# Decoder trunk on eight cores: each feed-forward layer as one program of the five engines, and a new order of work inside attention

**Trace summary.** The page is one execution under the profiler, slowest core; times in us unless marked ns, Lnnn a source line. Parts: engine busy times, 40 slices in busy tenths (PEclk is TensorE's granted clock), DMA queues, the critical chain, the costliest instruction groups (busy, mean ns, idle before and its releaser), DMA issues. The chain is left out here.

```text
span 2886.8 us, 66779 instructions; the slowest of 8 cores (2862.6 to 2886.8 us)
## 1 busy us (share of the span) xinstructions
PE 2181.0 (76%) x26240; PEld 1166.2 (40%) x26240; DVE 1615.5 (56%) x2267; ACT 1188.1 (41%) x1936; POOL 1085.4 (38%) x1053
## 2 busy tenths in 40 slices
PE   2378888888888364697949792889987399749974
PEld 0155655556555221243424341445544144314432
DVE  5355666666554166775178615456654577147825
ACT  2155665666555122343124311466654344104510
POOL 0345666666665233243054304011121144144413
PEclk7699999999999577798979896789977599879987
DMA  5321222221121240353324335111000144334432
GB/s 173 53 39 36 56 42 42 56 42 35 36 42 22 57 154 0 48 77 57 61 43 78 61 61 67 30 31 16 16 15 1 25 67 70 61 86 76 77 60 79
DMA packets 84532, 154.97 MB, mean 54 GB/s; under 512 B 33760, under 2 KB 35040, under 8 KB 82688
## 3 DMA queue, kind: packets, MB, share of 16 engines
q0 software_dynamic: 52480, 109.86, 23.3%
q1 hardware_dynamic: 31744, 40.84, 4.3%
HBM read 244.77 MB, written 15.73 MB: 90 GB/s over the span
## 5 line engine op out<-in xcount | busy, mean ns | idle before, releaser
L1227 PE MATMUL pp<-arena 128*128 128x512 bf16 x2816 | 618.6, 382 | 127.0 <-DMA arena<-w_up 127.0
L1227 PEld LDWEIGHTS pp<-arena 128*128 128x128 bf16 x2816 | 275.1, 98 | 470.1 <-issue 140.6
L1305 PE MATMUL pp<-arena 128*128 128x512 bf16 x1408 | 318.4, 387 | 62.1 <-PEq L97 62.1
L1214 POOL TENSOR_TENSOR arena<-arena 128x1024 bf16<-128x1024 f32 x88 | 207.4, 2357 | 360.5 <-DVE arena L1260 180.5
L1239 ACT ACTIVATE arena<-pp,par_sb 128x1024 f32<-128x1024 f32 x176 | 211.9, 1204 | 288.8 <-PE pp L1227 284.2
L1249 DVE SCALAR_TENSOR_TENSOR arena<-pp,par_sb,arena 128x1023 f32<-128x1023 f32 x176 | 225.6, 1282 | 126.7 <-ACT arena L1239 117.5
L1251 DVE SCALAR_TENSOR_TENSOR arena<-pp,par_sb,arena 128x1022 f32<-128x1022 f32 x176 | 225.5, 1281 | 18.4
L1305 PEld LDWEIGHTS pp<-arena 128*128 128x128 bf16 x1408 | 139.9, 100 | 236.8 <-issue 77.2
L798 ACT ACTIVATE arena<-pp 128x1536 bf16<-128x1536 f32 (+1 forms) x160 | 204.8, 1280 | 69.0 <-PE pp L622 56.3
L1328 DVE COPY arena<-pp 128x512 f32<-128x512 f32 x64 | 44.3, 692 | 328.2 <-PE pp L1305 328.2
L488 PE MATMUL pp<-arena 128*128 128x512 bf16 x768 | 201.1, 407 | 31.2 <-DVE arena L860 20.9
(11 more groups left out here) (225 smaller groups left out, 4704.6 us busy)
## 6 DMA issues: line engine op xcount, KB each, us to landing
arena<-w_up POOLq DMA_DIRECT2D x176, 256.0 KB, 4.5
arena<-w_rkv POOLq DMA_DIRECT2D x32, 768.0 KB, 7.2
arena<-w_down POOLq DMA_DIRECT2D x32, 704.0 KB, 6.3
arena<-x SPq DMA_DIRECT2D x8, 2048.0 KB, 22.5
arena<-w_q POOLq DMA_DIRECT2D x32, 256.0 KB, 4.4
y<-arena SPq DMA_DIRECT2D x32, 256.0 KB, 2.1
arena<-zs SPq DMA_DIRECT2D x4, 1024.0 KB, 25.4
hs<-arena SPq DMA_DIRECT2D x3, 1026.0 KB, 5.8
```

The lines of the kernel that those rows point to most:

```text
L1214: e.tensor_tensor(G[:, i, :], ga[i % 2], cv[n % 4], ALU.mult).then_inc(g_G, 1)
L1227: ins = e.matmul(k.bank((n % 4) * 2 + g), wup[N % NW][:, kk, :], hT[:, kk, 1 + tg * 512: 1 + (tg + 1) * 512], start=kk == 0, stop=kk == 7)
L1305: ins = e.matmul(k.bank((oc % 2) * 2 + g), wdn[oc % 2][:, kk, :], G[:, kk, g * 512:(g + 1) * 512], start=kk == 0, stop=kk == 21)
```

**Starting point.**

| what | before |
|---|---|
| time, median of 3 runs | 2942.86 us (2895.64, 2942.86, 3053.51) |
| profiled execution: time, span of its slowest core | 2888.31 us, 2886.8 us |
| PE, DVE, ACT, POOL busy | 2181.0, 1615.5, 1188.1, 1085.4 us |
| mean granted TensorE clock, that core | 0.866 |
| up matmuls (2,816 of 128x512, two layers) | 618.6 us |
| down matmuls (1,408) | 318.4 us |

**Reference program.**

```python
def rms_norm(x, g):
    xf = x.astype(jnp.float32)
    y = xf * lax.rsqrt(jnp.mean(xf * xf, axis=-1, keepdims=True) + RMS_EPS)
    return (y * g.astype(jnp.float32)).astype(x.dtype)
def conv_ffn(x, w_up, conv_w, conv_b, w_down):
    h = x @ w_up                                  # 1024 -> 5632
    h = lax.conv_general_dilated(h, conv_w[:, None, :], window_strides=(1,),
        padding=[(CONV_WIDTH - 1, 0)], feature_group_count=c) + conv_b   # 3 taps, causal
    a, u = jnp.split(h, 2, axis=-1)
    return (jax.nn.gelu(a, approximate=True) * u) @ w_down               # 2816 -> 1024
def reference(...):
    for l in range(DEPTH):                        # DEPTH = 2
        h = rms_norm(x, norm_g[l, 0])
        h = rwkv7_time_mix(h, ...) if l < 1 else swa_sink_attention(h, k_sh, v_sh, ...)
        x = x + rms_norm(h, norm_g[l, 1])
        h = conv_ffn(rms_norm(x, norm_g[l, 2]), w_up[l], conv_w[l], conv_b[l], w_down[l])
        x = x + rms_norm(h, norm_g[l, 3])
        if l == 0: k_sh, v_sh = shared_kv(x, kv_g, w_kv)
```

**Change tried.** The five programs of a feed-forward layer become one. The pre-norm is done for one half at a time, the second half's during the first half's down product. Its sum of squares uses matmuls with one column, followed by a power on GpSimd and a matmul that spreads the result, where before were all-ones matmuls of 512 columns, a square root on ScalarE and a reciprocal on VectorE. The post-norm of the first half (scaling on VectorE, residual sum on GpSimd) is woven into the second half's up blocks; GpSimd makes the residual sum in both halves, in place of the multiply by the reciprocal. Gelu works in place, so the product reads and frees two of the four `cv` buffers; the up product has three pairs of PSUM banks, before four. The down product rotates over six banks, and its first block is split at the 19th of 22 inputs. Both layers' halves prefetch: six blocks of `w_up` ahead, two of `w_down` during up, six of the second half's `w_up` during the first down.

In attention, runs of eight multiplies on VectorE are cut in two runs of four in neighbouring units, eight squares on ScalarE in four pairs; a unit's output (two units back) is put ahead of the maximum of the current unit on VectorE; the output transposes, two output products, some query products and the output norm move to later or earlier units.

The old functions are printed above; of the diff this is the core.

```diff
 def ffn(k, l):
     d = k.d
-    prenorm(k, 4 * l + 2, OFF_W, 1 if l == 0 else 2)
...
+    k.wreset(OFF_H)
+    A = lambda n, dt: k.walloc(n, dt)
+    h = A(8 * 1024, BF16).rearrange("p (c t) -> p c t", c=8)
+    G = A(22 * 1024, BF16).rearrange("p (k t) -> p k t", k=22)
...
+    wdn = [A(22 * 128, BF16).rearrange("p (k f) -> p k f", k=22) for _ in range(2)]
+    NW, PF = 8, 6
+    wup = [A(8 * 128, BF16).rearrange("p (k f) -> p k f", k=8) for _ in range(NW)]
+    o = A(8 * 1024, F32).rearrange("p (c t) -> p c t", c=8)
...
+    OFF_C = k.wtop
+    cv = [A(1024, F32) for _ in range(4)]
+    k.wreset(OFF_C)
+    sq = [A(8 * 512, BF16).rearrange("p (c t) -> p c t", c=8) for _ in range(2)]
...
-    for hf in range(2):
-        k.wreset(TOP)
-        ffn_up(k, l, hf, G, halo, wdn, cw, cb)
-        k.wreset(TOP)
-        ffn_down(k, l, hf, G, wdn)
...
-    wup = [k.walloc(8 * 128, BF16).rearrange("p (k f) -> p k f", k=8) for _ in range(NW)]
-    cv = [k.walloc(1024, F32) for _ in range(4)]
-    ga = [k.walloc(1024, F32) for _ in range(2)]
+    xs = lambda c, hf, g: k.xT[:, c, (2 * hf + g) * 512:(2 * hf + g + 1) * 512]
+    gs = [slice(0, 512), slice(512, 1024)]
+    pair = lambda n: k.ps[:, (n % 3) * 1024:(n % 3 + 1) * 1024]
...
     def pe(e, w):
+        def up(hf, n):
+            N = base(hf) + n
             w.wait_ge(d_wup[N % NW], 16 * (N // NW + 1))
-            if N >= 4:
-                w.wait_ge(v_cv, N - 3)
+            w.wait_ge(v_nm, NM0 + 8 * (norm(PRE[hf], 1) + 1))
+            if n < 3:
+                w.wait_ge(v_do, 2 * down(hf, 0))
+                w.wait_ge(v_cv, base(hf))
+            else:
+                w.wait_ge(v_cv, N - 2)
             for g in range(2):
-                tg = hf * 2 + g
                 for kk in range(8):
-                    ins = e.matmul(k.bank((n % 4) * 2 + g), wup[N % NW][:, kk, :], hT[:, kk, 1 + tg * 512: 1 + (tg + 1) * 512],
-                                   start=kk == 0, stop=kk == 7)
+                    ins = e.matmul(k.bank((n % 3) * 2 + g), wup[N % NW][:, kk, :], h[:, kk, gs[g]], start=kk == 0, stop=kk == 7)
             ins.then_inc(p_up, 1)
+        def down_block(hf, oc, g, lo=0, hi=22):
+            m = down(hf, oc)
+            q = 2 * m + g
+            w.wait_ge(d_wdn[m % 2], 16 * (m // 2 + 1))
+            if lo == 0:
+                w.wait_ge(v_cv, base(hf) + 42 + min(oc, 2))
+                if 2 * oc + g >= 6:
+                    w.wait_ge(v_do, q - 5)
+            for kk in range(lo, hi):
+                w.wait_ge(g_G, 22 * (2 * l + hf) + kk + 1)
+                ins = e.matmul(k.bank((2 * oc + g + 4) % 6), wdn[m % 2][:, kk, :], G[:, kk, gs[g]], start=kk == 0, stop=kk == 21)
+            if hi == 22:
+                ins.then_inc(p_dn, 1)
+        def stat(stage, g):
+            Q = norm(stage, g)
+            if stage < 2:
+                w.wait_ge(a_ns, 8 * (4 * l + 2 * stage + g + 1))
+            else:
+                w.wait_ge(a_os, 16 * (2 * l + stage - 2) + 15 + g)
+            w.wait_ge(v_ne, Q)
+            for tb in range(4):
+                for c in range(8):
+                    ins = e.matmul(k.bank(6, tb, tb + 1), sq[g][:, c, tb * 128:(tb + 1) * 128], k.onesb[:, 0:1], start=c == 0, stop=c == 7)
+            ins.then_inc(p_ns, 1)
+        def spread(stage, g):
+            Q = norm(stage, g)
+            w.wait_ge(g_np, Q + 1)
+            w.wait_ge(v_nm, NM0 + 8 * Q)
+            for tb in range(4):
+                ins = e.matmul(k.bank(7, tb * 128, (tb + 1) * 128), rs[:, g, tb:tb + 1].to_broadcast([128, 128]), k.ident, start=True, stop=True)
+            ins.then_inc(p_nb, 1)
+        stat(0, 0)
+        stat(0, 1)
+        spread(0, 0)
+        spread(0, 1)
+        for hf in range(2):
+            for n in range(44):
+                up(hf, n)
+                if hf == 1 and n == 0: stat(2, 1)
+                if hf == 1 and n == 2: spread(2, 0)
+                if hf == 1 and n == 15: spread(2, 1)
+            for oc in range(8):
+                if oc == 0:
+                    down_block(hf, 0, 0, 0, 19)
+                    down_block(hf, 0, 1, 0, 19)
+                    down_block(hf, 0, 0, 19, 22)
+                    down_block(hf, 0, 1, 19, 22)
+                else:
+                    down_block(hf, oc, 0)
+                    down_block(hf, oc, 1)
+                if hf == 0 and oc == 0: stat(1, 0)
+                if hf == 0 and oc == 0: stat(1, 1)
+                if hf == 0 and oc == 1: spread(1, 0)
+                if hf == 0 and oc == 3: spread(1, 1)
+            stat(2 + hf, 0)
+            if hf == 1: stat(3, 1)
+        spread(3, 0)
+        spread(3, 1)
     def act(e, w):
+        def squares(stage, g):
+            Q = norm(stage, g)
+            w.wait_ge(p_ns, Q - 1)
+            if stage == 1:
+                w.wait_ge(g_G, 22 * (2 * l) + 22)
+                w.wait_ge(v_cv, base(0) + 44)
+            for c in range(8):
+                e.activation(sq[g][:, c, :], xs(c, stage, g), AF.Square).then_inc(a_ns, 1)
+        def out_square(hf, oc, g):
+            q = 2 * down(hf, oc) + g
+            w.wait_ge(v_do, q + 1)
+            if oc == 0:
+                w.wait_ge(p_ns, norm(1 + hf, g) + 1 if hf == 0 else norm(2, g) + 1)
+                w.wait_ge(g_G, 22 * (2 * l + hf) + 22)
+                w.wait_ge(v_cv, base(hf) + 44)
+            e.activation(sq[g][:, oc, :], o[:, oc, gs[g]], AF.Square).then_inc(a_os, 1)
+        def conv(hf, n):
+            N, ch = base(hf) + n, chan(n)
+            i = N // 2
             w.wait_ge(p_up, N + 1)
+            w.wait_ge(g_G, i - 1)
+            if n < 4:
+                stage = 2 * hf
+                w.wait_ge(p_ns, norm(stage, 0) + 1 if n < 2 else norm(stage, 1) + 1)
+            e.activation(cv[n % 4], pair(n), AF.Identity, bias=cb(ch), scale=cw(2, ch)).then_inc(a_cv, 1)
+        def gate(hf, n):
+            w.wait_ge(v_cv, base(hf) + n)
+            e.activation(cv[(n - 1) % 4], cv[(n - 1) % 4], AF.Gelu_apprx_tanh).then_inc(a_ge, 1)
+        squares(0, 0)
+        squares(0, 1)
+        for hf in range(2):
+            for n in range(44):
+                conv(hf, n)
+                if n % 2 == 1:
+                    gate(hf, n)
+            if hf == 0:
+                squares(1, 0)
+                squares(1, 1)
+            for oc in range(8):
+                for g in range(2):
+                    out_square(hf, oc, g)
     def dve(e, w):
+        def taps(hf, n):
+            N, ch, C, ps = base(hf) + n, chan(n), cv[n % 4], pair(n)
             w.wait_ge(a_cv, N + 1)
             e.scalar_tensor_tensor(C[:, 1:1024], ps[:, 0:1023], cw(1, ch), C[:, 1:1024], ALU.mult, ALU.add).then_inc(v_c1, 1)
             w.wait_ge(v_c1, N + 1)
             ins = e.scalar_tensor_tensor(C[:, 2:1024], ps[:, 0:1022], cw(0, ch), C[:, 2:1024], ALU.mult, ALU.add)
             if hf == 0:
+                e.tensor_copy(halo[:, :, ch], ps[:, 1022:1024]).then_inc(v_cv, 1)
             else:
                 ins.then_inc(v_c2, 1)
+                w.wait_ge(v_c2, l * 44 + n + 1)
+                e.tensor_tensor(C[:, 0:2], C[:, 0:2], hz[:, :, ch], ALU.add).then_inc(v_cv, 1)
+        def mean(stage, g):
+            Q = norm(stage, g)
+            w.wait_ge(p_ns, Q + 1)
+            w.wait_ge(g_np, Q)
+            e.tensor_scalar(e4, k.bank(6, 0, 4), 1.0 / D, 1e-6, ALU.mult, ALU.add).then_inc(v_ne, 1)
+        def normed(hf, g):
+            Q = norm(hf, g)
+            w.wait_ge(p_nb, Q + 1)
+            if hf == 1:
+                w.wait_ge(p_up, base(1))
+            for c in range(8):
+                e.scalar_tensor_tensor(h[:, c, gs[g]], xs(c, hf, g), k.pcol(4 * l + 2, c), k.bank(7), ALU.mult, ALU.mult).then_inc(v_nm, 1)
+        def down_out(hf, oc, g):
+            q = 2 * down(hf, oc) + g
+            w.wait_ge(p_dn, q + 1)
+            w.wait_ge(g_dx, 16 * (2 * l + hf))
+            e.tensor_copy(o[:, oc, gs[g]], k.bank((2 * oc + g + 4) % 6)).then_inc(v_do, 1)
+        def scaled(hf, g, c):
+            Q = norm(2 + hf, g)
+            w.wait_ge(p_nb, Q + 1)
+            e.scalar_tensor_tensor(o[:, c, gs[g]], o[:, c, gs[g]], k.pcol(4 * l + 3, c), k.bank(7), ALU.mult, ALU.mult).then_inc(v_nm, 1)
+        mean(0, 0)
+        mean(0, 1)
+        normed(0, 0)
+        normed(0, 1)
+        for hf in range(2):
+            for n in range(44):
+                taps(hf, n)
+                if hf == 1 and n == 0: mean(2, 1)
+                if hf == 1 and 5 <= n < 13: scaled(0, 0, n - 5)
+                if hf == 1 and 17 <= n < 25: scaled(0, 1, n - 17)
+            if hf == 0:
+                halo_parts()
+            for oc in range(8):
+                for g in range(2):
+                    down_out(hf, oc, g)
+                if hf == 0 and oc == 0: mean(1, 0)
+                if hf == 0 and oc == 0: mean(1, 1)
+                if hf == 0 and oc == 1: normed(1, 0)
+                if hf == 0 and oc == 3: normed(1, 1)
+            mean(2 + hf, 0)
```

(145 more changed lines are left out.)

144 lines of the change are left out of this document (10 added, 134 removed).

**After the run.** Faster: a run takes 7.1% less time than it did.

| | before | after |
|---|---|---|
| ratio of the times, 95% interval | 1 | 0.9294 (0.9251 to 0.9336) |
| profiled execution, span of its slowest core | 2886.8 us | 2688.2 us |
| time, median of 4 runs (lowest) | 2919.25 (2890.57) us | 2756.55 (2683.66) us |
| first feed-forward layer | 630.4 us | 532.3 us |
| attention | 483.1 us | 475.0 us |

The three stages are medians over the eight cores, each from ScalarE's first table load or first square of a stage to that of the next. They save 98.1, 8.1 and 101.2 us, 207.4 together.

The account below looks back on a forecast made before the run. TensorE sets the feed-forward pace while it has work; the seams between programs cost. 172 us (two layers) + 14 (attention) - 3 = 183 from 2887: profile near 2704, measured about 2713; predicted 2715 us, range 2665 to 2790.

Parts of the forecast that it names:

- The head of a layer: First pre-norm matmul to first up matmul, 46 us: norming half the tokens with weights there leaves 24, so 22 us go.
- The seams between up and down: Feed-forward waits: both 15 us from up to down close, 42 us from down to second up shrink to about 8.
- The last tail stays the same: End of a feed-forward layer: sixteen residual sums on GpSimd still take 25 us, priced from its sixteen multiplies before (24.98 us).
- The woven post-norm: Second half's up blocks: 0.67 us on DVE and 1.56 on GpSimd per 3.5 us block, costing only 2 or 3 us.
- The way to the other side: Feed-forward matmuls: clock granted at say 0.81 without pauses costs about 220 us, giving some 2930; slower by over 2%: 0.02.
- Attention: 14 us: Halving runs of eight multiplies (5.36 us) on VectorE spares at most 2.7 us in ten places; half taken, about 14 us.
- the order of output and maximum: VectorE's order within an attention unit: claimed to be worth little, with no size of its own.
- the 38 matmuls that do not need the last products: First down block runs 38 matmuls before needing the last products, so both 15 us waits from up to down close.

**Why the prediction was right in sum, and where its terms were off.**

The main cause of the measured outcome is overlap: in the feed-forward layers TensorE no longer waits between one step and the next for norms, residual sums and weights. With all operations of the changed kernel kept but the steps put in series again, the kernel took 0.982 of the time before, against 0.9294 (0.9251 to 0.9336) with the change; the two layers went from 532.3 and 531.2 us back to 611.0 and 610.7. So about 79 us a layer are overlap. The other 20 a layer (before, the layers took 630.4 and 632.4 us) are what the run in series keeps. In the second layer, from the kernel before to that run, the head (ScalarE's table load to the first up matmul) went from 48.4 to 30.8 us, as it norms half the tokens, and the stretch from down to the second up, which norms the other half, from 43.9 to 54.6; the two down products, with no sums between their blocks, went from 81.3 to 77.5 and from 80.6 to 77.4, the two waits ahead of them lost 2 us together, and the last tail 6.

Point by point:

- *The forecast of 2715 us, a profile near 2704.* The profiled execution took 2690.1 us, with a span of 2688.2. The forecast saving of 183 us was 207 by the stages. In two layers the seams gave 19 us more than forecast, the tails 9 and the woven post-norm 3; attention gave 6 less, so the misses partly cancel in the sum.
- *The head of a layer: 46 us down to 24, 22 saved.* From ScalarE's table load to the first up matmul the second layer took 48.4 us and takes 26.2: 22.2 saved. This term was right.
- *The seams between up and down: 30 + 34 = 64 us a layer.* From the first up matmul to the last down matmul the saving was 545.2 - 471.8 = 73.4 us. The direction of every seam was right, the term was 9 us too small. TensorE's waits in that stretch fell from 15.15 + 1.07 + 41.77 + 16.05 = 74.0 us to 1.83 + 3.22 + 0.16 = 5.2, 69 saved where the forecast took 72 down to 8. About 5 us more, by the sum of the rows, came from the same up and down matmuls, for which the prediction had no term: behind the wait of 15.15 us the granted clock was 0.73 in the first 10 us, and the first 88 down matmuls took 21.72 us; after the change 88 in the middle of a down product take 19.16, and the second half's down product starts at a granted clock of 1.00. The new sums of squares gave nothing inside that stretch: they and the matmuls that spread their result take about 7 us of TensorE there, where the all-ones matmuls took about 6. Moving parts back one at a time priced them in the second layer: weights asked for late 41 us, the first half's post-norm ahead of the second up blocks 24 us, the second half's normed multiplies behind the first down product 14 us.
- *The last tail stays the same, 25 us of residual sums.* This step failed. From the last down matmul to the end 39.0 us became 33.2 in the second layer, and 36.9 became 34.1 in the first, to attention's start. The rows of the second layer, before and after:

```profile
2853.56 12.49 POOL L1289 TENSOR_TENSOR arena<-arena 128x512 f32<-128x512 f32 x8 [24.55 <-DVE arena L1333]
...
2867.18 3.34 DVE L1333 RECIPROCAL arena<-arena 128x512 f32<-128x512 f32 x1
2870.66 12.49 POOL L1289 TENSOR_TENSOR arena<-arena 128x512 f32<-128x512 f32 x8 [4.62 <-DVE arena L1333]
2872.03 12.34 DVE L1337 SCALAR_TENSOR_TENSOR arena<-arena,par_sb 128x512 f32<-128x512 f32 x8 [1.51 <-POOL arena L1289]
```

```profile
2659.77 19.60 POOL L1384 TENSOR_TENSOR arena<-arena 128x512 f32<-128x512 f32 x16 [0.48 <-DVE arena L1331]
```

  The sixteen residual sums took 19.6 us and not 25, and the reciprocal that stood between the two runs of eight multiplies is gone; together that is 2884.4 - 2853.6 = 30.8 us down to 19.6. The prediction took the price of one operation (1.56 us) from multiplies that ran beside another load on VectorE. Behind it 6 us are lost again: the last sum ends 8.8 us ahead of the end of the span, where before VectorE's last instruction ended 2.4 us ahead of it. No engine is busy in these 8.8 us; the trace holds a DRAIN of GpSimd of 8.54 us there, and one of 8.55 us at the end of the first layer, which stores nothing. Why it is so long, and whether it could start earlier, stays open.
- *The woven post-norm costs 2 or 3 us.* It cost nothing that can be seen: in a woven stretch TensorE was busy for 35.00 of 35 us, although VectorE was at 32.49.
- *The way to the other side, a lower clock once the pauses are gone.* It did not come. The granted clock was 1.00 in the woven stretch, and the mean over the program rose from 0.866 to 0.885: the stretches behind waits, at a lower clock, are fewer.
- *Attention: 14 us.* It was 8.1 us (483.1 to 475.0, medians over the cores). The step that failed was pricing a halved run of multiplies by VectorE's list alone. With the first four in unit 7 that unit shrinks from 8.4 to 6.1 us, but the second four hold a PSUM bank that an output product of unit 8 needs; TensorE waits 3.81 us for it, the values and the next scores wait behind, and in two groups of units that one grows from 4.3 to 10.2 us. With the query norm's run of eight alone put back, the stage took 471.4 us, 3.5 less. The rest of the miss, 2 or 3 us, stays open: half of 2.7 us in ten places was a guess, and no run priced the other places one by one. That the order of output and maximum is worth little was right: put back alone, the stage took 0.9 us more, no more than kernels with the same attention differ.

The seam from up to down had two causes side by side before the change, the end of a program and a request for weights behind the last product. The weights were there 2.4 us before TensorE started; the end of the program came last, as its row said, with a DRAIN of GpSimd of 7.91 us that ended 0.5 us before it. With one program kept and only the requests for weights moved late, TensorE waited 13.49 us there for `w_down`, against 15.15 before, so by these rows neither could have gone alone for much; no run tried the end of the program alone. The prediction gave another reason for the closing of this seam, the 38 matmuls that do not need the last products; it is true of the new order, but it needs both causes gone first. The Trainium skill's page "DMA: Bandwidth & Descriptors", section "Rules for kernel authors", says to issue a DMA early, compute, and wait for its semaphore late, so that its fixed cost overlaps. The runs here agree: the early requests are worth 41 us in the second layer.

**What to carry to other kernels.**

Where programs or stages follow each other, add up what TensorE waits between them and ask of each piece (norm, residual sum, weight landing) whether its input is there earlier or its result needed later; the late requests for weights were the largest piece here, 41 us of the second layer once the programs were one. A row names what ended last; ask also what ended just before it, as at a seam with two causes removing one gains only the difference. Before a long run on one engine is cut to let another through, look at which buffer its last part releases: cut in two, the run may hold that buffer until later than before. Price a step by rows next to the load that it will run beside, not beside the one that it ran with.

**What the runs showed of the hardware.**

GpSimd's f32 operation on 128x512 has two prices here. The instructions of the line of the multiplies before and of the line of the residual sums after (duration in ns, min/median/max):

```profile
L1289 POOL TENSOR_TENSOR arena<-arena x64: 1251/1704/1710, 1446.1 to 2881.4; 128x512 f32<-128x512 f32 x64
```

```profile
L1384 POOL TENSOR_TENSOR arena<-arena x64: 1252/1264/1297, 1447.1 to 2678.1; 128x512 f32<-128x512 f32 x64
```

The lowest are alike, so it isn't multiply against add; the median before is 36% above that lowest. Before, VectorE ran beside most of them with two tensors read from SBUF; after, with one from PSUM and one from SBUF. The Trainium skill's page "GPSIMD Engine Reference", section "Specifications", says that GpSimd shares its SBUF interfaces with VectorE and that they contend when a VectorE instruction has two SBUF inputs. The rows agree with it; no run here changed VectorE's inputs alone, so it is argued, not shown.

A sum of squares by 32 matmuls of one column took 0.94 us at the full clock, against 1.83 and 3.22 us of waiting ahead of two of them: its price is in the waits around it.

GpSimd's DRAIN at the end of a program took 7.7 to 9.0 us behind the up products before the change, over all cores, 8.5 us at the end of both feed-forward layers after it, and 3.15 us at the end of attention. The views do not list it, so it shows only as a wait of the other engines.
